# Two-layer hybrid decoder trunk on one core: the feed-forward hidden blocks held in three parts of 8, 8 and 6 in place of two of 12 and 10

## The chip, the cores and the metric

The kernel runs on one core of one Trainium2 chip. The metric is the device time of one execution in microseconds (us). The engines are TensorE (PE for its matmuls, PEld for its weight loads), VectorE (DVE), ScalarE (ACT), GpSimd (POOL) and SyncE (SP, which issues the DMA transfers). Each has its own queue of instructions and runs it in order; they meet at semaphores.

## What is computed

Two layers over a prompt of 512 tokens and 8 single-token samples, 520 columns in all, with 1,024 features. Each layer is a feed-forward block, a mixer (convolution and stick-breaking attention in layer 0, a Mamba-2 scan in layer 1) and a second feed-forward block. The change touches only the four feed-forward blocks. Cut to these, the reference is:

```python
D_MODEL = 1024; D_FF = 2816
def swiglu_ffn(x, norm_w, w_gate, w_up, w_down):
    h = rmsnorm(x, norm_w)
    return (jax.nn.silu(h @ w_gate) * (h @ w_up)) @ w_down
for layer in range(DEPTH):            # DEPTH = 2
    xp = xp + 0.5 * swiglu_ffn(xp, *f1)
    ...                               # the mixer of this layer
    xp = xp + 0.5 * swiglu_ffn(xp, *f2)
```

## The kernel before

Features lie on the 128 partitions, tokens along the free dimension: `xT` is the residual in 8 blocks (`KB`) of 128 x 520. The 2,816 hidden features are 22 blocks of 128 (`NF`). All products keep float32 precision by splitting each operand into a high part (rounded) and a low part (the rest) and adding three products: high by high, high by low, low by high (`mm3`, L239). With 520 columns in two halves of 260, one block of 128 x 128 weights takes 6 matmuls.

All weights of the kernel pass through one numbered sequence of **slots**. A slot has up to 2,048 columns of weights: for one hidden block the 8 gate and 8 up blocks, or for one of the 8 output blocks (`KB`) of the down product as many 128-column blocks as the part has hidden blocks. `raw`, `wh` and `wl` hold two slots each. For slot n, SyncE loads `raw` (L202) when the low half of slot n - 2 is made; ScalarE makes the high half `wh` (`split_hi`, L212) when the load has landed and slot n - 2 has been used (semaphore `w_used`); VectorE makes the low half `wl` (`split_lo`, L216) after that; TensorE waits for it (`w_ready`). ScalarE and VectorE issue the split of slot n + 1 at the head of their work for slot n.

A feed-forward block runs through `FPARTS`, two parts of 12 and 10 hidden blocks. For each part there is a phase "f" and a phase "d":

- Phase f, one slot for a hidden block: gate and up products; then VectorE scales both by the norm (L678, L680), ScalarE takes the SiLU (L530), VectorE multiplies (L684), ScalarE makes `hid_h` (L532) and VectorE `hid_l` (L687). These two buffers are as long as the longest part (`FA`).
- Phase d, 8 slots: each sums one output block over the part's hidden blocks in PSUM; VectorE adds half of it into `xT` (L691). The first slot of a phase d waits for each hidden block in turn (`hid_in`).

Only in the last part, as soon as an output block of `xT` is final, the next norm is prepared: ScalarE makes its high part `hh` (L277), VectorE the low part `hl` (L281), GpSimd sums the squares (L272, L274). In the fourth feed-forward block there is no next product; ScalarE scales `xT` into `hf` (L544), TensorE transposes it (L619, L621) behind the slot that follows, and ScalarE copies the result out (L552, L553). The mean of squares over the features is a matmul behind the first slot, or the first half of it, of the next stage (L289); the root (L295) and the reciprocal (L299) follow.

The phases are hardware loops whose body is two slots, u = 0 and u = 1. How many columns are split for the slot ahead is fixed for each of the two:

```python
def ahead(kind, part, u):
    return FPARTS[part][1] * P if kind == "d" and u == 0 else 2048
```

So the split that is issued at an even slot of a phase d covers the part's columns, and the one at an odd slot always 2,048.

Of the kernel before, what the change touches and what calls it, by code (L numbers as in the profile page):

```python
# [43 lines left out]
def bass_trunk(nc, d, o):  # L44
# [5 lines left out]
    KB = DM // P  # L50
    DFF = d["ffn1_gate"].shape[2]
    NF = DFF // P
    FA = (NF // 2 + 1) // 2 * 2
    FPARTS = [(0, FA), (FA, NF - FA)]
    NTT = T // P
    CCH = d["conv_a_w"].shape[2]
    CW = d["conv_a_w"].shape[1]
# [12 lines left out]
    assert PAGE == P and MN == P and HD == CCH == 4 * P and GB == 4 and MP == DH == 64 and KB == 8 and H2 % 2 == 0  # L70


    NS_FFN = NF + 2 * KB
    NS_A = 10 + 4
    M_ORDER = [("dt", 0, 0)] + [("x", 0, q) for q in range(3)]
    for g in range(MG):
# [11 lines left out]
    with ExitStack() as top:  # L88
# [86 lines left out]

        def ffn_parts(f, i, p):

            if i < FA:
                return ffn_f(f, i, p)
            if i < FA + KB:  # L180
                return ffn_d(f, 0, i - FA, p)
            if i < NF + KB:
                return ffn_f(f, i - KB, p)
            return ffn_d(f, 1, i - NF - KB, p)

        def ffn_f(f, F, p):
            w, l = FFN_W[f]
# [236 lines left out]
        def stage_ffn(f):  # L424
# [3 lines left out]
            with ExitStack() as st:  # L428
# [39 lines left out]
                        slot(t, 1)  # L468

                def is_end(kind, part):  # L470
                    return f == 3 and kind == "d" and part == 1

                def ahead(kind, part, u):

# [32 lines left out]
                @block.gpsimd  # L507
                def _(pool):

                    s0 = NF + KB  # L510
                    norm_zero(pool, ni + 1)
                    with pool.Fori(0, KB - int(f == 3)) as j:
                        pool.wait_ge(slot_out, S0 + s0 + 3 + j)
                        norm_sum(pool, ni + 1, j)

                @block.scalar
                def _(act):
                    for phase in phases:
                        kind, part, s0, iters = phase
                        f0, nf = FPARTS[part]  # L520

                        def slot(t, u):
                            n = N0 + s0 + u
                            if not is_last(kind, part, t, u):
                                split_hi(act, n + 1 + 2 * t, (n + 1) % 2, (n + 1) // 2 + t, ahead(kind, part, u))
                            if n == N0 and isinstance(t, int):
                                norm_root(act, ni, mean_bank)
                            if kind == "f":
                                act.wait_ge(g_scaled, H0 + f0 + u + 1 + 2 * t)
                                act.activation(gact[:, u, :], gact[:, u, :], ACT.Silu).then_inc(silu_done, 1)  # L530
                                act.wait_ge(hid_done, H0 + f0 + u + 1 + 2 * t)
                                act.activation(hid_h[:, u + 2 * t, :], hidf[:, u, :], ACT.Copy)\  # L532
                                    .then_inc(hid_hi, 1)
                            elif part == 1 and next_col is not None:
                                act.wait_ge(slot_out, S0 + s0 + u + 3 + 2 * t)
                                norm_split_hi(act, next_col, u + 2 * t)
                            elif is_end(kind, part):
                                j = u + 2 * t
                                act.wait_ge(slot_out, S0 + s0 + j + 3)
                                if j == KB - 1:  # L540
                                    act.activation(gact[:, 0, :], xT[:, j, :], ACT.Square).then_inc(fin["fin_sq"], 1)
                                if j >= 2:
                                    act.wait_ge(fin["fin_tr"], j - 1)
                                act.activation(hf[:, j % 2, :], xT[:, j, :], ACT.Copy, scale=vec[:, fcol + j:fcol + j + 1])\  # L544
                                    .then_inc(norm_hi, 1)
                                if j >= 1:
                                    token_copy(j - 1)

                        def token_copy(j):

                            act.wait_ge(fin["fin_tr"], j + 1)
                            act.activation(yout[:, 0:NTT, j * P:(j + 1) * P], tok_ps(j), ACT.Copy)  # L552
                            act.activation(yout[0:B, NTT, j * P:(j + 1) * P], PS[0:B, tok_bank(j) + 1, 0:P], ACT.Copy)\  # L553
                                .then_inc(fin["fin_cp"], 1)

                        run(act, phase, slot)
                    if f == 3:
                        act.wait_ge(norm_ms, 7)
                        act.activation(sdev[:, 0:NTT], PS[:, mean_out, 0:NTT], ACT.Sqrt, bias=epst[:, 0:1])
                        act.activation(sdev[0:B, NTT:NTT + 1], PS[0:B, mean_out, NTT:NTT + 1], ACT.Sqrt,  # L560
                                       bias=epst[0:B, 0:1]).then_inc(norm_sd, 1)
                        act.wait_ge(norm_rs, 7)
                        for t in (2, 3):
                            act.activation(yout[:, t, 0:DM - P], yout[:, t, 0:DM - P], ACT.Copy,
                                           scale=rstd[:, t:t + 1]).then_inc(fin["fin_cp"], 1)
                        act.wait_ge(fin["fin_tr"], KB)
                        act.activation(yout[0:B, NTT, 0:DM - P], yout[0:B, NTT, 0:DM - P], ACT.Copy,
                                       scale=rstd[0:B, NTT:NTT + 1])
                        act.activation(yout[0:B, NTT, lastk], PS[0:B, tok_bank(KB - 1) + 1, 0:P], ACT.Copy,
                                       scale=rstd[0:B, NTT:NTT + 1]).then_inc(fin["fin_cp"], 1)  # L570
# [81 lines left out]
                def _(dve):  # L652
                    if f == 0:
                        dve.sem_inc(slot_out, 2)
                    for phase in phases:
# [3 lines left out]
                        def slot(t, u):  # L659
                            n = N0 + s0 + u  # L660
                            if not is_last(kind, part, t, u):
                                split_lo(dve, n + 1 + 2 * t, (n + 1) % 2, ahead(kind, part, u))
                            if n == N0 and isinstance(t, int):
                                norm_rstd(dve, ni)
                            b = 4 * (n % 2)
                            dve.wait_ge(w_used, n + 3 + 2 * t)
                            if n == N0 and isinstance(t, int) and f == 1:
                                dve.wait_ge(stored, 32)
                                dve.wait_ge(SA["kv_out"], 80)
                            if n == N0 and isinstance(t, int) and f == 3:  # L670
                                dve.wait_ge(stored, 16 * stores_before)
                                dve.wait_ge(SM["ho_st"], 16 * MG)
                                for i in range(4):
                                    dve.wait_ge(SM[f"ms_st{i}"], 16 * MG * B // 4)
                            if kind == "f":
                                i = H0 + f0 + u + 1 + 2 * t
                                r = halves(rstd[:, :])
                                dve.tensor_tensor(halves(gact[:, u, :]), PS[:, b:b + 2, 0:H2], r, ALU.mult)\  # L678
                                    .then_inc(g_scaled, 1)
                                dve.tensor_tensor(halves(hidf[:, u, :]), PS[:, b + 2:b + 4, 0:H2], r, ALU.mult)\  # L680
                                    .then_inc(up_scaled, 1)
                                dve.wait_ge(up_scaled, i)
                                dve.wait_ge(silu_done, i)
                                dve.tensor_tensor(hidf[:, u, :], hidf[:, u, :], gact[:, u, :], ALU.mult)\  # L684
                                    .then_inc(hid_done, 1)
                                dve.wait_ge(hid_hi, i)
                                dve.tensor_tensor(hid_l[:, u + 2 * t, :], hidf[:, u, :],  # L687
                                                  hid_h[:, u + 2 * t, :].bitcast(F32),
                                                  ALU.subtract).then_inc(slot_out, 1)
                            else:  # L690
                                dve.scalar_tensor_tensor(  # L691
                                    out=halves(xT[:, u + 2 * t, :]), in0=PS[:, b:b + 2, 0:H2], scalar=0.5,
                                    in1=halves(xT[:, u + 2 * t, :]), op0=ALU.mult, op1=ALU.add)\
                                    .then_inc(slot_out, 1)
                                if part == 1 and next_col is not None:
                                    norm_split_lo(dve, ni + 1, next_col, u + 2 * t)
                        run(dve, phase, slot)
                    if f == 3:
# [1698 lines left out]
```

## Time and profile before

| what | value |
| --- | --- |
| median of 3 runs | 2532.5 us (2532.11 to 2532.87) |
| profiled execution | 2535.86 us, its span 2534.1 us |
| PE busy | 2364.5 us, 93% of the span |
| DVE, ACT, POOL busy | 1316.2, 782.6, 475.4 us |
| mean granted TensorE clock | 0.963 of full speed |
| feed-forward blocks, between the first and the last | about 31 to 420, 807 to 1193, 1193 to 1574 and 2123 to 2521 us |

The table's busy times are averages over stages of different kinds. The feed-forward blocks take some 1,550 us; the two mixers lie at 420 to 807 and 1574 to 2123 us. Matmuls are pipelined, so that their times overlap in the list: one of 260 columns is shown with 0.28 us, while the next one starts 0.12 us later.

### The profile page before, as it was taken

How to read it: one execution, taken by the hardware profiler on the slowest of the kernel's cores; microseconds unless marked ns; L12 is line 12 of the kernel's file. 1: busy time of each engine (PE TensorE's matmuls, PEld its weight loads, DVE VectorE, ACT ScalarE, POOL GpSimd, SP SyncE). 2: the span in 40 equal slices, each digit the busy share in tenths (PEclk: the TensorE clock that was granted, in tenths of full speed). 3: DMA queues.
4: the chain of work that ended last, by engine and by line, in shares of the span. 5: the costliest groups of instructions: out<-in, count | busy, mean ns of one | idle time of the engine just before them, and what ended most of it. 6: DMA issues, size and time to landing. Idle time of an engine off the chain costs nothing.

```text
span 2534.1 us, 45882 instructions
## 1 busy us (share of the span) xinstructions
PE 2364.5 (93%) x19297; PEld 2262.5 (89%) x19297; DVE 1316.2 (52%) x1393; ACT 782.6 (31%) x917; POOL 475.4 (19%) x353
## 2 busy tenths in 40 slices
PE   6999999986889999999999999989898978999998
PEld 6999999873559999999999999979797857999998
DVE  4443445767664443345443345777777757443442
ACT  4221222215442222223222223443433323221223
POOL 2000002683213000003000003051525264000002
PEclk9999999986898999999999999999999998999999
DMA  4323325562522333324323323333333322323322
GB/s 120 98 81 104 83 78 171 150 199 68 167 84 67 83 85 97 95 69 118 85 80 103 89 75 105 87 106 99 96 109 92 96 84 78 95 75 108 88 75 76
DMA packets 411834, 248.19 MB, mean 98 GB/s; under 512 B 11634, under 2 KB 386778, under 8 KB 411664
## 3 DMA queue, kind: packets, MB, share of 16 engines
q1 hardware_dynamic: 411255, 246.28, 34.1%
q8 instruction: 89, 1.46, 0.3%
q14 instruction: 30, 0.25, 0.0%
q10 hardware_dynamic: 460, 0.20, 0.0%
HBM read 232.48 MB, written 14.61 MB: 98 GB/s over the span
## 4 chain that ended last, share of the span: by engine, by line
PE 77%; DVE 10%; ACT 5%; POOL 4%; issue 3%; DMA 1%; SPq 0%; ACTq 0%; POOLq 0%; DVEq 0%
PE PS L239 68%; POOL prod L910 2%; PE PS L1128 2%; DVE xcs L2113 1%; PE PS L1074 1%; DVE wl L216 1%; ACT wh L212 1%; DVE cbuf L1309 1%; PE PS L1918 1%; PE PS L1007 1%; PE PS L1018 1%; DVE xcs L2295 1%; DVE hl L281 1%; DVE grs L2197 1%; PE PS L1822 1%
## 5 line engine op out<-in xcount | busy, mean ns | idle before, releaser
L239 PE MATMUL PS<-hh,wh 128*128 128x260 f32 x3792 | 774.9, 286 | 26.0 <-DVE hl L281 12.9
L239 PE MATMUL PS<-hh,wl 128*128 128x260 f32 x3792 | 768.4, 284 | 0.0
L239 PE MATMUL PS<-hl,wh 128*128 128x260 f32 x3792 | 768.0, 284 | 0.0
L239 PEld LDWEIGHTS PS<-hh,wh 128*128 128x128 f32 x3792 | 589.5, 190 | 37.8 <-issue 30.6
L239 PEld LDWEIGHTS PS<-hh,wl 128*128 128x128 f32 x3792 | 588.8, 190 | 0.2
L239 PEld LDWEIGHTS PS<-hl,wh 128*128 128x128 f32 x3792 | 588.2, 190 | 0.2
L216 DVE TENSOR_TENSOR wl<-raw,wh 128x2048 fp32r<-128x2048 f32 (+2 forms) x195 | 449.3, 2304 | 217.1 <-ACT wh L212 217.0
L212 ACT ACTIVATE wh<-raw 128x2048 fp32r<-128x2048 f32 (+2 forms) x195 | 354.7, 1819 | 300.2 <-PE PS L239 266.0
L272 POOL TENSOR_TENSOR sqr<-xT 128x520 f32 (+1 forms) x47 | 51.6, 1098 | 1498.8 <-DVE xT L691 1417.5
L239 PE MATMUL PS<-hid_l,wh 128*128 128x260 f32 x1408 | 283.6, 283 | 0.0
L239 PE MATMUL PS<-hid_h,wl 128*128 128x260 f32 x1408 | 283.3, 282 | 0.0
L239 PE MATMUL PS<-hid_h,wh 128*128 128x260 f32 x1408 | 283.2, 282 | 0.0
L678 DVE TENSOR_TENSOR gact<-PS,rstd 128x520 f32<-128x520 f32 x88 | 61.6, 700 | 387.9 <-PE PS L239 387.9
L530 ACT ACTIVATE gact<-gact 128x520 f32<-128x520 f32 x88 | 56.2, 638 | 656.3 <-DVE gact L678 656.3
L239 PEld LDWEIGHTS PS<-hid_h,wh 128*128 128x128 f32 x1408 | 217.0, 188 | 0.0
L239 PEld LDWEIGHTS PS<-hid_h,wl 128*128 128x128 f32 x1408 | 216.7, 188 | 0.0
L239 PEld LDWEIGHTS PS<-hid_l,wh 128*128 128x128 f32 x1408 | 216.6, 188 | 0.0
L691 DVE SCALAR_TENSOR_TENSOR xT<-PS,xT 128x520 f32 (+1 forms) x64 | 44.8, 700 | 209.2 <-PE PS L239 209.2
L1696 POOL TENSOR_TENSOR ms_t<-xdt,bcs 128x512 f32<-128x512 f32 x32 | 48.1, 1502 | 310.7 <-DMA bcs<-brow 277.4
L687 DVE TENSOR_TENSOR hid_l<-hidf,hid_h 128x520 f32 (+1 forms) x88 | 61.7, 701 | 80.2 <-ACT hid_h L532 80.2
L1309 DVE SCALAR_TENSOR_TENSOR cbuf<-uA,cwv,cbuf 128x512 f32<-128x512 f32 x90 | 83.3, 926 | 2.7
L532 ACT ACTIVATE hid_h<-hidf 128x520 f32 (+1 forms) x88 | 56.3, 639 | 81.5 <-DVE hidf L684 81.5
(304 smaller groups left out, 2439.8 us busy)
## 6 DMA issues: line engine op xcount, KB each, us to landing
raw<-in_ffn_gate_dram SPq DMA_DIRECT2D x88, 512.0 KB, 3.9
raw<-in_ffn_up_dram SPq DMA_DIRECT2D x88, 512.0 KB, 5.2
raw<-in_ffn_down_dram SPq DMA_DIRECT2D x64, 384.0 KB, 4.1
raw<-in_ffn_down_dram SPq DMA_DIRECT2D x64, 320.0 KB, 3.6
raw<-in_m_in_proj_dram SPq DMA_DIRECT2D x40, 512.0 KB, 5.3
page<-in_cache_sb_v_dram SPq DMA_DIRECT2D x48, 256.0 KB, 3.0
raw<-in_ab_in_proj_dram SPq DMA_DIRECT2D x20, 512.0 KB, 5.6
ms_b<-in_state_ssm_dram SPq DMA_DIRECT2D x32, 256.0 KB, 3.0
```

The source lines that it names most:

```text
L212: act.activation(wh[:, p, 0:cols], raw[:, p, 0:cols], ACT.Copy).then_inc(w_hi, 1)
L216: dve.tensor_tensor(wl[:, p, 0:cols], raw[:, p, 0:cols], wh[:, p, 0:cols].bitcast(F32), ALU.subtract).then_inc(w_ready, 1)
L239: ins = pe.matmul(out, x[:, k0, c:c + m], y[:, k, half * H2:(half + 1) * H2], start=k == 0 and a == 0, stop=k == nk - 1 and a == 2)
L272: pool.tensor_tensor(sqr[:, :], xT[:, j, :], xT[:, j, :], ALU.mult).then_inc(norm_sq, 1)
L530: act.activation(gact[:, u, :], gact[:, u, :], ACT.Silu).then_inc(silu_done, 1)
L532: act.activation(hid_h[:, u + 2 * t, :], hidf[:, u, :], ACT.Copy)\
L678: dve.tensor_tensor(halves(gact[:, u, :]), PS[:, b:b + 2, 0:H2], r, ALU.mult)\
L687: dve.tensor_tensor(hid_l[:, u + 2 * t, :], hidf[:, u, :], hid_h[:, u + 2 * t, :].bitcast(F32), ALU.subtract).then_inc(slot_out, 1)
L910: pool.tensor_tensor(prod[:, i % 2, :], kplace[(b % 2) * NPG + pg], qb[:, b % 2, :], ALU.mult)\
L1128: ins = pe.matmul(PS[:, 2 * j + h, 0:H2], x[:, n % 2, (j * KB + k) * P:(j * KB + k + 1) * P], y[:, k, h * H2:(h + 1) * H2], start=first an ...
L1309: ch(dve.scalar_tensor_tensor(out=out, in0=uA[:, c, w:w + T], scalar=col, in1=out, op0=ALU.mult, op1=ALU.add))
L1696: pool.tensor_tensor(t, col(xdt, b), bc, ALU.mult).then_inc(S["g_chain"], 1)
```

## The change

The hidden blocks are held in three parts of 8, 8 and 6. `hid_h` and `hid_l` shrink from 12 to 8 blocks. Each feed-forward block has 22 + 3 x 8 = 46 slots in place of 38; the number of matmuls and of bytes that are loaded for it is the same, and each output block is added into `xT` three times in place of two. The preparation of the next norm stays in the last part, which now has 6 blocks.

```diff
-    FA = (NF // 2 + 1) // 2 * 2
-    FPARTS = [(0, FA), (FA, NF - FA)]
+    FA = (NF + 5) // 6 * 2
+    FPARTS = [(0, FA), (FA, FA), (2 * FA, NF - 2 * FA)]
+    LAST = len(FPARTS) - 1
...
-    NS_FFN = NF + 2 * KB
+    NS_FFN = NF + len(FPARTS) * KB
...
-            if i < FA:
-                return ffn_f(f, i, p)
-            if i < FA + KB:
-                return ffn_d(f, 0, i - FA, p)
-            if i < NF + KB:
-                return ffn_f(f, i - KB, p)
-            return ffn_d(f, 1, i - NF - KB, p)
+            for part, (f0, nf) in enumerate(FPARTS):
+                if i < nf:
+                    return ffn_f(f, f0 + i, p)
+                if i < nf + KB:
+                    return ffn_d(f, part, i - nf, p)
+                i -= nf + KB
...
-                    return f == 3 and kind == "d" and part == 1
+                    return f == 3 and kind == "d" and part == LAST
...
-                    s0 = NF + KB
+                    s0 = NS_FFN - KB
...
-                            elif part == 1 and next_col is not None:
+                            elif part == LAST and next_col is not None:
...
-                                if part == 1 and next_col is not None:
+                                if part == LAST and next_col is not None:
```

On VectorE, the loop of the last down product of the first feed-forward block (its body is two slots; `wl` is the low half of the weights of the slot ahead, `hl` the low part of the next norm) reads before:

```order
L216 TENSOR_TENSOR wl<-raw,wh 128x1280 [waits w_hi]
L666 REGISTER_ALU
L691 ISA [waits w_used]
L691 SCALAR_TENSOR_TENSOR xT<-PS,xT 128x520
L280 REGISTER_ALU
L281 ISA [waits norm_hi]
L281 SCALAR_TENSOR_TENSOR hl<-xT,vec,hh 128x520
L216 TENSOR_TENSOR wl<-raw,wh 128x2048 [waits w_hi]
L666 REGISTER_ALU
L691 ISA [waits w_used]
L691 SCALAR_TENSOR_TENSOR xT<-PS,xT 128x520
```

and now:

```order
L216 TENSOR_TENSOR wl<-raw,wh 128x768 [waits w_hi]
L666 REGISTER_ALU
L691 ISA [waits w_used]
L691 SCALAR_TENSOR_TENSOR xT<-PS,xT 128x520
L280 REGISTER_ALU
L281 ISA [waits norm_hi]
L281 SCALAR_TENSOR_TENSOR hl<-xT,vec,hh 128x520
L216 TENSOR_TENSOR wl<-raw,wh 128x2048 [waits w_hi]
L666 REGISTER_ALU
L691 ISA [waits w_used]
L691 SCALAR_TENSOR_TENSOR xT<-PS,xT 128x520
```

The order is the same; the first split is cut from 1,280 to 768 columns, the second one is 2,048 columns wide in both.

On ScalarE, the same loop (`wh` is the high half of the weights of the slot ahead, `hh` the high part of the next norm) reads before:

```order
L212 ACTIVATE wh<-raw 128x1280 [waits w_used]
L535 REGISTER_ALU
L277 ISA [waits slot_out]
L277 REGISTER_ALU
L277 ACTIVATE hh<-xT,vec 128x520
L210 ISA
L212 ACTIVATE wh<-raw 128x2048 [waits w_used,landed0]
```

and now:

```order
L212 ACTIVATE wh<-raw 128x768 [waits w_used]
L535 REGISTER_ALU
L277 ISA [waits slot_out]
L277 REGISTER_ALU
L277 ACTIVATE hh<-xT,vec 128x520
L210 ISA
L212 ACTIVATE wh<-raw 128x2048 [waits w_used,landed0]
```

Here too only the width of the first split differs, and the norm's part stands ahead of the second split in both.

## Rows read from the trace of the kernel before

**Rows 1.** The page's busy times; one stretch: length, busy time by engine, clock, DMA, GB/s.

```profile
PE 2364.5 (93%) x19297; PEld 2262.5 (89%) x19297; DVE 1316.2 (52%) x1393; ACT 782.6 (31%) x917; POOL 475.4 (19%) x353
...
818.00:1198.00 380.00, 380.00 (x3167) 379.97 (x3166) 164.06 (x151) 102.59 (x93) 22.43 (x17) 1.00 0.33 91
```

**Rows 2.** The chain at the first mixer's start, in order of time: start, length, what.

```profile
412.96 7.18 PE PS L239 x60
420.14 0.89 PE PS L289 x4
```

**Rows 3.** PE's instructions in order of time: first matmuls of down slots 0 and 1.

```profile
1135.09 0.40 PE L239 MATMUL PS<-hid_h,wh 128*128 128x260 f32 x2
...
1142.30 0.40 PE L239 MATMUL PS<-hid_h,wh 128*128 128x260 f32 x2
```

**Rows 4.** DVE's instructions there, last part of the second feed-forward block.

```profile
1138.41 0.70 DVE L687 TENSOR_TENSOR hid_l<-hidf,hid_h 128x520 f32 x1 [0.95 <-ACT hid_h L532]
1139.44 1.49 DVE L216 TENSOR_TENSOR wl<-raw,wh 128x1280 fp32r<-128x1280 f32 x1 [0.33 <-ACT wh L212]
1142.61 0.70 DVE L691 SCALAR_TENSOR_TENSOR xT<-PS,xT 128x520 f32 x1 [1.68 <-PE PS L239]
...
1146.13 2.43 DVE L216 TENSOR_TENSOR wl<-raw,wh 128x2048 fp32r<-128x2048 f32 x1 [0.90 <-ACT wh L212]
...
1152.68 2.26 DVE L216 TENSOR_TENSOR wl<-raw,wh 128x1280 fp32r<-128x1280 f32 x1 [0.26 <-ACT wh L212]
```

**Rows 5.** ACT's instructions there.

```profile
1138.15 1.26 ACT L212 ACTIVATE wh<-raw 128x1280 fp32r<-128x1280 f32 x1
...
1144.19 1.90 ACT L212 ACTIVATE wh<-raw 128x2048 fp32r<-128x2048 f32 x1
```

**Rows 6.** POOL's sum of squares there.

```profile
1151.91 1.68 POOL L274 TENSOR_TENSOR ssum<-ssum,sqr 128x520 f32<-128x520 f32 x1
```

**Rows 7.** DVE's instructions in the first part's down product, second feed-forward block.

```profile
959.73 0.70 DVE L691 SCALAR_TENSOR_TENSOR xT<-PS,xT 128x520 f32 x1 [2.46 <-PE PS L239]
961.55 2.29 DVE L216 TENSOR_TENSOR wl<-raw,wh 128x2048 fp32r<-128x2048 f32 x1 [1.13 <-ACT wh L212]
```

**Rows 8.** The chain ahead of the kernel's first slot: the time from VectorE's end.

```profile
29.96 0.14 issue
```

**Rows 9.** The chain in the last feed-forward block: the transposes between two down slots.

```profile
2489.68 0.11 PE PS L619
2489.79 0.44 PE PS L621 x4
```

**Rows 10.** DVE's instructions in the last feed-forward block's last part.

```profile
2467.03 0.70 DVE L691 SCALAR_TENSOR_TENSOR xT<-PS,xT 128x520 f32<-128x520 f32 x1 [1.57 <-PE PS L239]
2470.34 2.29 DVE L216 TENSOR_TENSOR wl<-raw,wh 128x2048 fp32r<-128x2048 f32 x1 [2.60 <-ACT wh L212]
...
2481.97 0.70 DVE L691 SCALAR_TENSOR_TENSOR xT<-PS,xT 128x520 f32<-128x520 f32 x1 [2.95 <-PE PS L239]
2485.91 2.29 DVE L216 TENSOR_TENSOR wl<-raw,wh 128x2048 fp32r<-128x2048 f32 x1 [3.24 <-ACT wh L212]
```

**Rows 11.** PE's first matmuls after three gaps in the mixers; idle time before in brackets.

```profile
497.90 0.70 PE L239 MATMUL PS<-hh,wh 128*128 128x260 f32 x2 [2.08 <-DVE vbuf L1354]
514.03 0.47 PE L239 MATMUL PS<-hh,wh 128*128 128x260 f32 x2 [1.79 <-DVE kT L1354]
2065.99 0.50 PE L239 MATMUL PS<-hh,wh 128*128 128x260 f32 x2 [2.28 <-DVE xcs L2323]
```

**Rows 12.** Stretches behind these gaps; columns as in rows 1, the clock third from last.

```profile
498.00:501.00 3.00, 3.00 (x15) 3.00 (x16) 1.75 (x3) 1.20 (x3) 3.00 (x3) 0.50 0.56 158
515.50:518.50 3.00, 3.00 (x16) 3.00 (x16) 1.62 (x3) 2.14 (x2) 3.00 (x3) 0.51 0.42 114
2066.00:2070.00 4.00, 4.00 (x33) 4.00 (x34) 1.00 (x2) 0.76 (x1) 3.84 (x3) 1.00 0.31 95
```

**Rows 13.** DMA issues by line: count, KB each, median us to landing.

```profile
raw<-in_ffn_up_dram SPq DMA_DIRECT2D x88, 512.0 KB, 5.2
```

## The prediction

> **What bounds the kernel now.** I read the busy shares first, then the stretches, then the chain, then the engines around one handover. TensorE is busy 93% of the span, and in the stretch 818 to 1198 us, which is one whole feed-forward block, it is busy 380.00 us of 380.00 at a granted clock of 1.00 (2.4 GHz) with 3,167 matmuls [rows 1]: 0.120 us for one, no gap. So in the feed-forward blocks the span is the number of matmuls, and whatever opens a gap on TensorE there lengthens the kernel by as much; nothing that is taken off another engine shortens it. The number of matmuls is not changed: 22 blocks times 8 outputs in either split. A gain has no source here, so the question is whether the new parts open gaps.
>
> A slot on TensorE lasts its matmuls. Gate/up: 96, 11.52 us. Down over 12, 10, 8 and 6 blocks: 72, 60, 48 and 36 matmuls, 8.64, 7.20, 5.76 and 4.32 us. The 10-block slot is in the trace: down slot 0 starts at 1135.09 and slot 1 at 1142.30 [rows 3]. There are two buffers of split weights, so those of slot n + 2 can be made only when slot n has ended: the high half on ScalarE, then the low half on VectorE. Slot n + 1 has to be at least as long as this refill, or TensorE waits. Before, it is; the new slots of 4.32 us have to be held against it.
>
> **The refill in the last part.** Take slot 0 as ended at 1142.30 [rows 3]. VectorE adds the result into xT from 1142.61, 0.31 us later; ScalarE first scales xT for the next norm and then starts the 2,048-column high half at 1144.19, for 1.90 us [rows 5]; VectorE starts the low half at 1146.13 and takes 2.43 us, to 1148.56 [rows 4]. That is 6.26 us after the slot ended. Before, slot 1 covered it with 7.20 us, 0.94 us to spare. With 6 blocks slot 1 lasts 4.32 us, and 1.94 us stick out. It is so for every even slot: the odd pass of the loop always splits 2,048 columns, though a down slot of 6 blocks needs 768; only the other pass is cut to 768. Moreover VectorE's queue is in order: the addition for slot 1 now stands behind the late low half. The time that the write to the wait of TensorE needs after an engine's end is 0.14 us in the first slot of the kernel [rows 8]; I take 0.1.
>
> Step by step, with time 0 where TensorE takes up the last down product. Its sixth block needs the last hid_l, which VectorE finished at 1138.41 + 0.70 = 1139.11, that is at 4.02 [rows 3, 4]; five blocks last 3.60, so TensorE waits to 4.12 and slot 0 ends at 4.84. The odd slot 1: ScalarE begins its high half at 1138.15, or 3.06 [rows 5]; 1.90 us for 2,048 and 1.26 for 1,280 columns [rows 5] give 0.83 for 768, an estimate; the low half, 2.29 for 2,048 [rows 7] and 1.49 for 1,280 [rows 4], gives 0.96, and starts after hid_l at 4.02: 4.98, so slot 1 starts at 5.08 in place of 4.32. Slot 2 starts 4.84 + 6.26 + 0.1 = 11.20 in place of 8.64, and ends at 15.52. Slot 3: VectorE adds slot 1 from 11.1, GpSimd sums squares meanwhile. A split of 1,280 columns that ran beside GpSimd took 2.26 us in place of 1.49 [rows 4, 6], so the 768-column half ends between 14.7 and 15.7, just about when slot 2 does: nothing, or up to 0.3 us, which the next even slot swallows since it hangs on the end of slot 2 alone. Then each pair of slots repeats 4.32 + 6.36 = 10.68 us in place of 8.64: slot 4 at 21.88, slot 6 at 32.56, and the first slot of the next stage, whose split comes in the same way, at 43.24 in place of 34.56. **8.68 us** for each of the first three feed-forward blocks, 26.0 in all. Nothing gives it back after: the mixer's first slot is followed on TensorE by the mean and by the root and reciprocal that all wait for it [rows 2], and between the two middle feed-forward blocks TensorE has no gap.
>
> **The last feed-forward block** has no next norm but transposes to the output: 0.11 + 0.44 us of TensorE after each slot from the second on [rows 9]. The refill there: low half from 2485.91 to 2488.20, 6.23 us after the addition at 2481.97 began; for the first pair, which has no token copy in it, 2472.63 less 2467.03, 5.60 [rows 10]. With 0.31 before and 0.1 behind: 6.64 and 6.01. Slot 2 starts at 4.84 + 6.01 = 10.85, slots 4 and 6 each 4.32 + 6.64 = 10.96 later, slot 6 at 32.77; slot 7 follows after 4.32 + 0.55 and ends at 41.96. Without waits it would end at 8 x 4.32 + 6 x 0.55 = 37.86. **4.1 us.**
>
> **The two parts of 8 blocks** cost nothing by the same account. Away from the last part the refill has no norm in it: the addition starts at 959.73, 0.31 after its slot's end, and the 2,048-column low half ends at 961.55 + 2.29 = 963.84 [rows 7], 4.42 after the slot's end, against a slot of 5.76. At the change to down, the eighth block needs hid_l at 5.04 and has it at 4.02; slot 1 needs its 1,024 columns at 5.76 and has them at about 4.13 + 1.23 = 5.36. With the handover 0.3 us are left; if they are not, it is 0.1 or 0.2 eight times. The eight more additions into xT in each feed-forward block (0.70 us each) lie in VectorE's idle time and the loads keep their bytes. The first load of the next stage is issued when the low half of slot 6 is done, 6.2 us before its split; the later of its two transfers lands 5.2 us after its issue [rows 13]: it fits narrowly, and may cost some tenths three times.
>
> Sum so far: 26.0 + 4.1 = **30.1 us**.
>
> **The clock.** The new gaps are about 1.8 us once and 2.0 us three times in each of three blocks; the last block's are 0.9 to 1.2. What such a gap does to the clock the trace shows from both sides. After gaps of 2.08 and 1.79 us the matmuls went on [rows 11], and the granted clock fell to 0.50 (1.2 GHz) at once or a microsecond later, for some 3 us; after one of 2.28 us it stayed at 1.00 [rows 11, 12]. Three microseconds at half clock held 15 or 16 matmuls where 4.0 at full clock held 33 [rows 12], so some 9 or 10 were lost, 1.2 us; with the edges of the stretch I take 1.4, an estimate. It would lie in the even slot on whose end the next refill hangs, so it counts in full. I take four of the nine gaps of 2.0 us, 5.6 us, since the rows go either way; the ends are none, 0, and all twelve, 16.8.
>
> The Trainium skill (TensorE: Matmul & The Clock Gate, section Why this matters for your kernels) warns only of idle gaps longer than these; by it the clock stays and the sum remains 30.1 us. The two rows after 2.08 and 1.79 us speak against it, the one after 2.28 us for it.
>
> **Forecast**: 30.1 + 5.6 = 35.7 us. The span of the profiled execution, 2534.1, becomes 2569.8; the median of the runs is 1.6 below that span, so 2532.5 + 35.7 = 2568.2 us, 1.4% slower.
>
> **Rivals.**
> A. The same waits, but the clock never falls: 2532.5 + 30.1 = 2562.6. For it: dense matmuls on both sides of each gap, and the 2.28 us gap; against it the other two.
> B. Every gap from 1.8 us on drops the clock: 2562.6 + 16.8 = 2579.4. Against it the 2.28 us gap.
> C. The wait in front of the two mixers is given back there, since VectorE and ScalarE lead at their starts: 4.1 us less than the forecast, 2564.1. Against it: TensorE's first slot stands ahead of the mean [rows 2].
> D. Not slower. VectorE and ScalarE would make the halves of the slot after next before the norm work of the slot just ended, so that the refill is the 4.42 of the earlier parts, 4.52 with the handover. Then an even slot sticks out 0.2 us: about 1.4 us in each of three blocks and 0.8 in the last, 5.0 us, 2537.5, the edge of no change; it decides at a refill of 4.3 us. Against it: both queues are in order, and the rows of the order have the addition and the norm's low half ahead of the next split.
>
> **How the numbers follow.** A measurement of this kernel tells about 0.2% (5 us) from no change. Forecast 0.57, A 0.23, B 0.08, C 0.06, D 0.03; 0.03 for a cost that I don't see. Slower in all but D and half of the rest. The range runs from 2558, which is A with C's 4.1 us off, to 2582, which is B with some tenths for the loads and the 8-block parts.
>
> **What would show it.** Right: gaps of about 2 us on TensorE ahead of down slots 2, 4 and 6 and of the next stage's first slot, ended by VectorE's low half of the split, only in the part of 6 blocks; none in the parts of 8; even slots starting 10.7 us apart, or 12 where the clock reads 0.50; the last block's gaps near 1 us. Wrong: 2,048-column splits that end in time, a gap in the 8-block parts, a gap ended by a DMA, or a feed-forward block that is not some 9 us longer than 380 plus its losses of clock.

## The result and the profile after

The changed kernel takes 2565.1 us in the median (2563.2 to 2569.4, 4 runs) against 2532.3 us before (2529.0 to 2532.9, 4 runs): a ratio of 1.0135, interval 1.0117 to 1.0152. That is 32.8 us more. Forecast were 35.7 us more, 2568.2 us, with a range from 2558 to 2582.

The gaps stand where the working had them. These are TensorE's first matmuls behind a gap in the second and the last feed-forward block of the changed kernel (columns as in [rows 3], the idle time ahead of it and what ended it in brackets; in the kernel before there is no gap at either place):

```profile
1165.38 0.51 PE L239 MATMUL PS<-hid_h,wh 128*128 128x260 f32 x2 [0.35 <-DVE hid_l L687]
1172.59 0.50 PE L239 MATMUL PS<-hid_h,wh 128*128 128x260 f32 x2 [1.79 <-DVE wl L216]
1183.34 0.51 PE L239 MATMUL PS<-hid_h,wh 128*128 128x260 f32 x2 [1.67 <-DVE wl L216]
1194.13 0.50 PE L239 MATMUL PS<-hid_h,wh 128*128 128x260 f32 x2 [1.73 <-DVE wl L216]
1204.83 0.51 PE L239 MATMUL PS<-hh,wh 128*128 128x260 f32 x2 [1.64 <-DVE wl L216]
...
2516.81 0.51 PE L239 MATMUL PS<-hid_h,wh 128*128 128x260 f32 x2 [0.66 <-DVE wl L216]
2527.68 0.51 PE L239 MATMUL PS<-hid_h,wh 128*128 128x260 f32 x2 [0.90 <-DVE wl L216]
2538.56 0.50 PE L239 MATMUL PS<-hid_h,wh 128*128 128x260 f32 x2 [0.90 <-DVE wl L216]
```

The first row is the sixth hidden block of down slot 0, which waits for `hid_l`. The next three are slots 2, 4 and 6, and the fifth is the next stage's first slot: these four wait for the low half `wl`, as do the last three, which are slots 2, 4 and 6 of the fourth block. Even slots start 10.75, 10.79 and 10.70 us apart; without waits it would be 8.64. The list gives a gap from the modelled end of the last matmul, so a step of 2.1 us in the starts is shown as 1.7. In the parts of 8 blocks there is no gap.

VectorE in the same place, the rows that answer to [rows 4]:

```profile
1165.24 0.95 DVE L216 TENSOR_TENSOR wl<-raw,wh 128x768 fp32r<-128x768 f32 x1
1166.52 0.70 DVE L691 SCALAR_TENSOR_TENSOR xT<-PS,xT 128x520 f32 x1 [0.33 <-PE PS L239]
1168.38 0.76 DVE L281 SCALAR_TENSOR_TENSOR hl<-xT,vec,hh  x1 [1.16 <-ACT hh L277]
1170.03 2.43 DVE L216 TENSOR_TENSOR wl<-raw,wh 128x2048 fp32r<-128x2048 f32 x1 [0.89 <-ACT wh L212]
1172.38 0.69 DVE L691 SCALAR_TENSOR_TENSOR xT<-PS,xT 128x520 f32 x1
...
1174.89 2.06 DVE L216 TENSOR_TENSOR wl<-raw,wh 128x768 fp32r<-128x768 f32 x1
```

The addition of slot 0 starts at 1166.52 and the 2,048-column low half for slot 2 ends at 1170.03 + 2.43 = 1172.46. That is 5.94 us, as before (1142.61 to 1148.56 in [rows 4] is 5.95), only that the slot beside it is now 4.32 us long. TensorE goes on at 1172.59. The addition of slot 1, at 1172.38, has no idle time ahead of it: it stood behind that low half.

### The profile page after: what moved, and what is told of

Read it like the earlier page. It is cut to its first block, busy times and chain, and to the rows that moved or that the text cites. A ratio compares the mean times of both kernels' runs of the same rounds, so it can differ in the third digit from the quotient of the medians.

```text
span 2561.5 us, 46554 instructions
## 1 busy us (share of the span) xinstructions
PE 2373.4 (93%) x19297; PEld 2270.6 (89%) x19297; DVE 1378.9 (54%) x1457; ACT 816.0 (32%) x949; POOL 476.1 (19%) x353
## 4 chain that ended last, share of the span: by engine, by line
PE 74%; DVE 11%; ACT 6%; POOL 4%; issue 3%; DMA 1%; SPq 0%; ACTq 0%; DVEq 0%; POOLq 0%
PE PS L239 66%; DVE wl L216 2%; POOL prod L910 2%; ACT wh L212 2%; PE PS L1128 2%; DVE cbuf L1309 1%; DVE xcs L2113 1%; PE PS L1074 1%; PE PS L1918 1%; PE PS L1007 1%; DVE xcs L2295 1%; PE PS L1018 1%; DVE grs L2197 1%; POOL ms_b L1698 0%; PE PS L1822 0%
## 5 line engine op out<-in xcount | busy, mean ns | idle before, releaser
L239 PE MATMUL PS<-hh,wh 128*128 128x260 f32 x3792 | 776.8, 286 | 30.9 <-DVE hl L281 12.9
L216 DVE TENSOR_TENSOR wl<-raw,wh 128x2048 fp32r<-128x2048 f32 (+2 forms) x227 | 492.6, 2170 | 225.6 <-ACT wh L212 224.6
L212 ACT ACTIVATE wh<-raw 128x2048 fp32r<-128x2048 f32 (+2 forms) x227 | 388.5, 1712 | 340.4 <-PE PS L239 306.7
L691 DVE SCALAR_TENSOR_TENSOR xT<-PS,xT 128x520 f32 (+1 forms) x96 | 67.0, 698 | 157.3 <-PE PS L239 157.3
```

The lines of the kernel that those rows point to most:

```text
L212: act.activation(wh[:, p, 0:cols], raw[:, p, 0:cols], ACT.Copy).then_inc(w_hi, 1)
L216: dve.tensor_tensor(wl[:, p, 0:cols], raw[:, p, 0:cols], wh[:, p, 0:cols].bitcast(F32), ALU.subtract).then_inc(w_ready, 1)
L239: ins = pe.matmul(out, x[:, k0, c:c + m], y[:, k, half * H2:(half + 1) * H2], start=k == 0 and a == 0, stop=k == nk - 1 and a == 2)
L691: dve.scalar_tensor_tensor(out=halves(xT[:, u + 2 * t, :]), in0=PS[:, b:b + 2, 0:H2], scalar=0.5, in1=halves(xT[:, u + 2 * t, :]), op0=ALU ...
```

## The experiments

Five of the seven kernels below change only the feed-forward blocks' parts, splits or the place of the next norm's work; their medians are compared with those of the kernel before as it ran beside them. The last two are repetitions.

**Two parts, the last one short.** If the short last part is the cause and not the number of parts, two parts of 16 and 6 must cost the same.

```diff
-    FA = (NF + 5) // 6 * 2
-    FPARTS = [(0, FA), (FA, FA), (2 * FA, NF - 2 * FA)]
+    FA = 16
+    FPARTS = [(0, 16), (16, 6)]
```

> Two parts of 16 and 6 blocks. Theory (the refill of the split weights, 6.26 us with the next norm's work in it, against down slots of 4.32 us in the last part): the same gaps as with 8, 8 and 6, 1.7 to 1.9 us of idle TensorE ahead of slots 2, 4, 6 and of the next stage's first slot, 0.7 to 0.9 us in the last block; 28 to 36 us over the kernel before, 2560 to 2569 us. Rival (the third part, with its own change from gate/up to down and its own loop, is what costs): two parts as before, so no gaps and about 2532 us.

2568.9 us against 2531.2 us: ratio 1.015 (1.0133 to 1.0167), 37.7 us more, where 28 to 36 were expected and the three parts cost 32.8. TensorE's first matmuls behind a gap in its second feed-forward block:

```profile
1170.81 0.51 PE L239 MATMUL PS<-hid_h,wh 128*128 128x260 f32 x2 [0.34 <-DVE hid_l L687]
1178.02 0.51 PE L239 MATMUL PS<-hid_h,wh 128*128 128x260 f32 x2 [1.74 <-DVE wl L216]
1190.35 0.49 PE L239 MATMUL PS<-hid_h,wh 128*128 128x260 f32 x2 [1.89 <-DVE wl L216]
1201.14 0.51 PE L239 MATMUL PS<-hid_h,wh 128*128 128x260 f32 x2 [1.71 <-DVE wl L216]
1211.86 0.50 PE L239 MATMUL PS<-hh,wh 128*128 128x260 f32 x2 [1.66 <-DVE wl L216]
```

The same five gaps, so they need no third part. The step of 12.33 us after slot 2 (1178.02 to 1190.35) holds a fall of the granted clock, one of three in this profile; without the three the last parts of the four blocks are some 31 us longer, as in the changed kernel.

**The same number of parts, the last one long.** Parts of 6, 6 and 10: two short parts, but without the next norm's work in them.

```diff
-    FA = (NF + 5) // 6 * 2
-    FPARTS = [(0, FA), (FA, FA), (2 * FA, NF - 2 * FA)]
+    FA = 10
+    FPARTS = [(0, 6), (6, 6), (12, 10)]
```

> Three parts of 6, 6 and 10 blocks. Theory: in the last part a slot of 7.20 us covers the refill of 6.26, no gap; in the two parts of 6 the refill has no norm work in it and takes 4.4 to 4.5 us against 4.32, so gaps of at most 0.2 us ahead of even slots, and 0.35 us for the last hidden block at each change: about 1.3 us a part, 8 to 11 us in all, 2540 to 2543 us. Rival (the third part costs, or short slots by themselves): about 2565 us or more, since two of the parts are short.

2558.4 us against 2531.2 us, ratio 1.0114 (1.0097 to 1.0131): 27 us more and not 8 to 11. The last part has no gap, as the theory wanted. But each short part took 3.1 to 3.9 us too long. About half of that, 1.4 to 2.2 us, lies in a place that the expectation had taken for almost free: ahead of the first gate/up slot of the part that follows. The rest is the wait for the last `hid_l` (some 0.7 us) and small steps ahead of slots 2, 4 and 6. TensorE, VectorE, SyncE's queue and ScalarE there, in the first feed-forward block:

```profile
140.35 0.50 PE L239 MATMUL PS<-hh,wh 128*128 128x260 f32 x2 [1.29 <-DVE wl L216]
...
127.73 2.29 DVE L216 TENSOR_TENSOR wl<-raw,wh 128x2048 fp32r<-128x2048 f32 x1 [1.13 <-ACT wh L212]
137.92 2.29 DVE L216 TENSOR_TENSOR wl<-raw,wh 128x2048 fp32r<-128x2048 f32 x1 [2.33 <-ACT wh L212]
...
130.19 0.37 SPq L202 DMA_DIRECT2D raw<-in_ffn_gate_dram  x1
130.66 0.54 SPq L202 DMA_DIRECT2D raw<-in_ffn_up_dram  x1
...
135.97 1.92 ACT L212 ACTIVATE wh<-raw 128x2048 fp32r<-128x2048 f32 x1 [5.02 <-DMA raw<-in_ffn_up_dram]
```

Read backwards: TensorE's slot waits for the low half at 137.92; that for ScalarE's high half at 135.97; and that for the load of the `up` columns, issued at 130.66. The load could not be issued sooner, since its buffer came free with the 2,048-column low half of down slot 6, which ended at 127.73 + 2.29 = 130.02. From the issue at 130.19 to TensorE at 140.35 the chain takes 10.2 us; the two slots of 4.32 that lie beside it are 8.6. The width of the split costs twice here: in the refill, and in the load that waits for the wide low half. The eight short parts take 37.7 (this one, 102.69 to 140.35) to 38.4 us where 34.56 is nominal; together that is 27 us, the whole loss.

**The changed kernel with the width cut.** Parts of 8, 8 and 6; in the last part each split covers 768 columns, except the last one, which is for the next stage. The loop is written out on ScalarE and VectorE so that a pass can have its own width. By the theory most of the loss goes; were GpSimd's sharing with VectorE the cause, it would stay. Left out are the lines that hand `t` to `ahead` and call `run_split` in place of `run`.

```diff
-                def ahead(kind, part, u):
+                def ahead(kind, part, u, t=None):
+                    if kind == "d" and (u == 0 or (isinstance(t, int) and t < KB // 2 - 1)):
+                        return FPARTS[part][1] * P
+                    return 2048
-                    return FPARTS[part][1] * P if kind == "d" and u == 0 else 2048
...
+                def run_split(eng, phase, slot):
+                    kind, part, s0, iters = phase
+                    if kind == "d" and part == LAST:
+                        for j in range(2 * iters):
+                            slot(j // 2, j % 2)
+                        return
+                    run(eng, phase, slot)
```

> 8, 8 and 6, and in the last part each split is only as wide as the slot ahead needs, 768 columns, but for the last one, 2,048 for the next stage. Theory: the refill of a 768-column slot ends about 5.0 us after the slot (addition 0.33 after its end, low half 4.57 after that, as at the odd slots of the changed kernel, 0.1 to TensorE), 0.7 us over the slot; 0.34 us a slot, 2.0 in the part, and 2.0 still ahead of the next stage, 0.5 at the change to down: 4.5 us in each of three blocks and 0.5 in the last, 14 us, 2546 us. Rival (GpSimd's sum of squares, beside which VectorE stands still, sets the refill and not the width): gaps stay near 1.8 us, 2562 us or more.

2542.8 us, ratio 1.0049 (1.0032 to 1.0066): of the 33 us some 11.6 are left. TensorE and VectorE in the second feed-forward block:

```profile
1167.54 0.51 PE L239 MATMUL PS<-hid_h,wh 128*128 128x260 f32 x2 [0.26 <-DVE wl L216]
1176.85 0.51 PE L239 MATMUL PS<-hid_h,wh 128*128 128x260 f32 x2 [0.26 <-DVE wl L216]
1186.17 0.51 PE L239 MATMUL PS<-hid_h,wh 128*128 128x260 f32 x2 [0.32 <-DVE wl L216]
1196.75 0.51 PE L239 MATMUL PS<-hh,wh 128*128 128x260 f32 x2 [1.55 <-DVE wl L216]
...
1172.17 0.70 DVE L700 SCALAR_TENSOR_TENSOR xT<-PS,xT 128x520 f32<-128x520 f32 x1 [0.31 <-PE PS L239]
...
1174.67 2.05 DVE L216 TENSOR_TENSOR wl<-raw,wh 128x768 fp32r<-128x768 f32 x1
```

Even slots now start 9.31 and 9.32 us apart in place of 10.7, where 8.64 is nominal; the gap ahead of the next stage, whose split stays 2,048 wide, is nearly as before (1.55 us, in the changed kernel 1.64). So the width of the odd pass's split carries most of the loss. That the loop is written out is not what helps: in the fourth block it was so already in the changed kernel, with gaps of 0.66 to 0.90 us ahead of slots 2, 4 and 6, and with the narrow split there is none. What is left within the part of the second block comes with the norm's work ahead of the split and with GpSimd beside it: from the addition (line L700 here) to the end of the low half it is 4.55 us (1172.17 to 1176.72), and of these the low half takes 2.05 us, nearly as long as the 1,280-column one of [rows 4], where 0.95 is its time alone.

**And the next norm's work put behind.** As the last kernel; besides, the high and low parts of the norm for one output block are made after the split that follows, so that the refill has nothing in front of it but the addition.

```diff
 (ScalarE)
-                            elif part == 1 and next_col is not None:
-                                act.wait_ge(slot_out, S0 + s0 + u + 3 + 2 * t)
-                                norm_split_hi(act, next_col, u + 2 * t)
+                            elif part == LAST and next_col is not None:
+                                j = u + 2 * t
+                                for i in ([j - 1] if j else []) + ([j] if j == KB - 1 else []):
+                                    act.wait_ge(slot_out, S0 + s0 + i + 3)
+                                    norm_split_hi(act, next_col, i)
 (VectorE)
+                            if kind == "d" and part == LAST and next_col is not None and u + 2 * t:
+                                norm_split_lo(dve, ni + 1, next_col, u + 2 * t - 1)
                             dve.wait_ge(w_used, n + 3 + 2 * t)
```

> As split_narrow, and in the last part of the first three feed-forward blocks ScalarE and VectorE make the split of the slot after next ahead of the next norm's parts of the slot just ended. Theory: a refill of 768 columns then ends some 2.5 us after its slot, the one for the next stage (2,048 columns) 4.5 us, 0.2 us over; with 0.5 us at the change to down 0.7 us in each of three blocks and 0.5 in the last, under 4 us, 2533 to 2537 us. Rival (the norm's work is only moved, and its lateness shows at the next stage's start, where TensorE waits for hl or for the mean of squares): the gaps ahead of slots 2, 4 and 6 go but 1 to 2 us return at each of three stage starts, 2538 to 2542 us.

2534.0 us, ratio 1.0013 (1.0002 to 1.0024): some 3 us more than before, at the edge of what can be told from no change. The second feed-forward block's last part, the stretch 1151 to 1195 us (columns as in [rows 1]), with VectorE and GpSimd in it (L704 is the addition here):

```profile
1151.00:1195.00 44.00, 43.59 (x357) 42.95 (x357) 31.32 (x30) 17.90 (x22) 28.57 (x17) 1.00 0.42 117
...
1165.67 0.70 DVE L704 SCALAR_TENSOR_TENSOR xT<-PS,xT 128x520 f32<-128x520 f32 x1 [0.96 <-PE PS L239]
1166.61 0.96 DVE L216 TENSOR_TENSOR wl<-raw,wh 128x768 fp32r<-128x768 f32 x1 [0.24 <-ACT wh L212]
1167.48 1.55 DVE L281 SCALAR_TENSOR_TENSOR hl<-xT,vec,hh 128x520 fp32r<-128x520 f32 x1
...
1166.62 1.85 POOL L272 TENSOR_TENSOR sqr<-xT 128x520 f32 x1 [0.76 <-DVE xT L704]
```

From the addition's start to the end of the low half it is now 1.90 us, where the changed kernel has 5.94. TensorE is idle 0.41 us in 44, nearly all of it at the last `hid_l`. GpSimd makes and sums its squares in this stretch too. The split still lies beside its first operation, but it starts first (1166.61 against 1166.62) and keeps its 0.96 us; the operation takes 1.85 us, in the changed kernel 1.05, and the norm's low part behind it 1.55, there 0.76. With the width and the order changed the three parts cost next to nothing: each last part of the first three blocks is still 1.0 us longer than its matmuls (1151.76 to 1187.33, 35.57 against 34.56). They bring nothing either, since TensorE had no gap to give back.

**Short parts ahead, the width cut there.** Parts of 6, 6 and 10, all down products with splits as wide as the part. If the load that waits for the wide low half is the cause of the three_6_6_10 loss, that loss must go.

```diff
 (to the changed widths and run_split above)
-    FA = (NF + 5) // 6 * 2
-    FPARTS = [(0, FA), (FA, FA), (2 * FA, NF - 2 * FA)]
+    FA = 10
+    FPARTS = [(0, 6), (6, 6), (12, 10)]
-                    if kind == "d" and part == LAST:
+                    if kind == "d":
```

> Parts of 6, 6 and 10 as in three_6_6_10, and in all down products each split is only as wide as the slot ahead needs (768 or 1,280 columns), but for the last one ahead of a gate/up slot. Theory after the miss of three_6_6_10: there the load of the next part's first gate/up slot (1 MB) could be issued only when the 2,048-column split of down slot 6 was done, 4.5 us after slot 4, and landed some 5.8 us later, after the end of slot 6; with 768 columns it is issued 2.4 us earlier, lands in time, and the gaps of 1.3 to 2.0 us ahead of that slot go to 0.1 to 0.2 us, as do the small ones between pairs. Left: 0.45 us for the last hidden block and 0.2 us at the end of each of eight short parts, 5 us, 2536 us. Rival (the DMA rate itself bounds the short parts, or the short slots by something else): the gaps stay above 1 us, 2545 to 2558 us.

2540.6 us against 2530.4 us, ratio 1.0034 (1.0024 to 1.0045): 10.2 us in place of 27.2. The same places as above, the first gate/up slot after the first short part:

```profile
139.01 0.51 PE L239 MATMUL PS<-hh,wh 128*128 128x260 f32 x2 [0.15 <-DVE wl L216]
...
126.88 0.96 DVE L216 TENSOR_TENSOR wl<-raw,wh 128x768 fp32r<-128x768 f32 x1 [0.24 <-ACT wh L212]
...
128.01 0.37 SPq L202 DMA_DIRECT2D raw<-in_ffn_gate_dram  x1
128.48 0.53 SPq L202 DMA_DIRECT2D raw<-in_ffn_up_dram  x1
...
134.64 1.92 ACT L212 ACTIVATE wh<-raw 128x2048 fp32r<-128x2048 f32 x1 [3.47 <-PE PS L239]
```

The load is issued 2.2 us sooner (128.01 in place of 130.19, with slot 6 at 130.06 and 130.15), and ScalarE now waits for TensorE and no longer for the DMA. The gap went from 1.29 to 0.15. Expected were 2536: each short part still takes 35.6 us (103.44 to 139.01) where 34.56 is nominal. 0.45 of that is a step at the last `hid_l`, 0.31 the step at the gate/up slot, and the rest lies in steps too small to name; the expectation was 0.4 us short for each of the eight.

**Both kernels again.** In the changed kernel's profile the attention mixer is 7.3 us shorter than in the profile of before, though the change does not touch it: from the marker after the mixer's first slot to the next feed-forward block 370.3 us (441.86 to 812.20) against 377.6 (430.19 to 807.82). Does this belong to the kernel, or to the one execution?

> The kernel before, unchanged, for a second profile. The first profile's attention mixer, from the first wait of TensorE in it to the second feed-forward block, took 377.6 us, that of the changed kernel 370.3 and those of the four experiments 370 to 374 us. If the 377.6 was chance (waits for cache pages), this one lies near 371 to 374 us; if it belongs to the kernel before, near 377 us. No gap of TensorE in the feed-forward blocks beyond their starts.

> The changed kernel, unchanged, for a second profile. The gaps of 1.7 to 1.9 us and those of 0.7 to 0.9 us in the last block in the same places within 0.1 us, since they are sums of fixed durations; the granted clock falling after some of the gaps, two of twelve in the first profile, not necessarily the same ones; if the falls hang on the place in the program they are the same two.

The unchanged kernels, one profiled execution each: 2538.8 us for before, 2559.8 for the changed one. The gaps of the changed kernel stand where they stood, within 0.1 us but for those next behind a fall of the clock; the clock fell once, and not at one of the two places of the first profile. The mixer takes 378.6 us in the one (431.34 to 809.96) and 369.6 in the other (440.60 to 810.16), and 370.5 to 374.0 in the profiles of the five experiments. So the long mixer comes with the kernel before, in profiled executions. The chain of waits shows what differs, before first, then the changed kernel (start, length, what):

```profile
679.84 5.19 DMA page<-in_cache_sb_v_dram
...
686.59 4.56 PE PS L1018 x8
```

```profile
688.82 3.82 DMA page<-in_cache_sb_v_dram
...
693.85 2.35 PE PS L1018 x8
```

And the stretches behind it (columns as in [rows 1]) of before and of the changed kernel:

```profile
688.00:692.00 4.00, 4.00 (x12) 2.35 (x10) 0.00 (x0) 0.00 (x0) 0.00 (x0) 0.50 0.79 242
```

```profile
692.70:696.00 3.30, 3.22 (x56) 2.17 (x56) 3.19 (x4) 0.25 (x1) 1.09 (x1) 1.00 0.79 258
```

Before, TensorE waits 3.19 us for a page of the cache, and the granted clock stands at 0.50 (1.2 GHz) for some 10 us after it (686 to 696); in the changed kernel the same wait is 0.52 us and the clock stays at 1.00. The mixer of the changed kernel begins some 11.7 us later and its loads lie otherwise; why the page comes sooner there was not tried. Nor can be seen how often the executions without a profile have this wait: the two profiled ones of before, 2535.9 and 2538.8 us, lie 4 to 8 us above the medians of before (2530.4 to 2532.3). The medians' difference of 32.8 us agrees with the feed-forward blocks' own sum below and not with the 27.4 us by which the two profiled spans differ. The profiled execution of norm_behind, whose mixer is a short one, took 2533.0 us and so was not slower than its median of 2534.0, while those of before were. That the mixer's gain is mostly absent without a profile is what this suggests, not what it shows.

## Why the prediction was right

Direction, size and place came as forecast. By its steps:

- **The bound.** The number of matmuls is 19,297 in both; TensorE's busy time hardly moved from [rows 1]:

```profile
PE 2373.4 (93%) x19297; PEld 2270.6 (89%) x19297; DVE 1378.9 (54%) x1457; ACT 816.0 (32%) x949; POOL 476.1 (19%) x353
```

VectorE's 63 us more of work, 32 additions and 32 more low halves, cost nothing by themselves; what cost is where they stand.

- **The refill of 6.26 us against a slot of 4.32.** Even slots 10.75, 10.79 and 10.70 us apart against 10.68 in the working. Slot 0 to slot 2 took 11.29 (1161.30 to 1172.59) against 11.20. The last part of the second block took 43.53 us (1161.30 to 1204.83) in place of 34.56, so 8.97 more where 8.68 were summed: 0.3 us under, in steps of 0.02 to 0.1 at each hand-over.
- **hid_l and the narrow split of slot 1.** Both small waits are there: the sixth block's, and slot 1 some 0.15 us late. The 768-column low half, estimated from wider ones at 0.96 us, took 0.95. Beside GpSimd it took 2.06, the upper end of the working, and ended at 1176.95, just as slot 2 did: no gap.
- **The last block.** 41.80 us (2506.07 to 2547.87) against 41.96 summed, so 3.9 us where 4.1 were forecast.
- **The parts of 8** have no gap. The load for the next stage, which the working had as a narrow fit that may cost some tenths, cost nothing: ScalarE's high half for it starts at 1200.43, right behind its work before. That such a fit can fail shows at another place, in three_6_6_10, where the load is issued 2.2 us later than in narrow_6_6_10.
- **Waits of TensorE**, by what ended them, in the changed kernel (us in total, times, longest):

```profile
PE PS L239 <- DVE wl L216: 21.5, 14, 1.9
...
PE PS L239 <- DVE hid_l L687: 1.4, 4, 0.4
```

The 14 waits are the three even slots of four blocks (12) and two of the three starts of a next stage; the third one, at 425.81, is listed with 1.85 us and no releaser. The other row is the sixth hidden block, once in each of the four blocks. No gap there is ended by a DMA.

- **The clock, the step that was mis-sized.** Four of nine gaps at 1.4 us were assumed, 5.6 us. The price was about right: from an even slot after which the clock fell to the next gap's end it is 12.28 us (413.53 to 425.81) or 12.31 (1563.06 to 1575.37), some 1.55 more than for the others. The number was too high: two falls in this profile, one in after_again, three in two_16_6, six in the 36 gaps of that kind (twelve in each profile). The three stretches below are of the changed kernel, the first and the third with a fall to 0.50 (1.2 GHz) in a part of it, the second without:

```profile
413.50:416.50 3.00, 2.97 (x15) 2.98 (x16) 1.87 (x3) 1.47 (x2) 2.16 (x2) 0.59 0.61 174
1172.00:1176.00 4.00, 3.41 (x28) 3.42 (x29) 2.85 (x4) 1.47 (x2) 2.60 (x2) 1.00 0.35 99
1563.00:1566.00 3.00, 2.94 (x18) 2.95 (x19) 1.86 (x3) 1.47 (x2) 2.13 (x2) 0.72 0.45 131
```

So 1.6 to 3.1 us in place of 5.6. The truth lies between the forecast and rival A.

- **The sum.** The last parts of the four blocks were 34.0 us longer in this profile, 30.9 of it without the clock (30.1 summed), 3.1 of it the two falls. The medians say 32.8. The forecast's 35.7 is over by 2.9: the clock by some 2.5 to 4, against some 1 us that the hand-overs were under. The medians alone could not have told this: their interval is 29.6 to 38.5 us and holds the forecast as well as rival A. The waits and the clock are read from the traces.
- **Rivals.** B (all gaps drop the clock) falls with 6 of 36. C (the waits ahead of the mixers are given back) falls: from the attention mixer's first slot to its marker 16.05 us (425.81 to 441.86), before 15.94 (414.25 to 430.19); at the Mamba mixer 11.76 (1596.88 to 1608.64), before 11.73 (1573.76 to 1585.49). D needs what norm_behind does; the changed kernel does not do it.

The Trainium skill (TensorE: Matmul & The Clock Gate, section Why this matters for your kernels) speaks only of idle gaps longer than these 1.6 to 1.9 us. It held for 30 of the 36 gaps; after the other six the clock fell all the same.

Which parts of the cause are shown: that the number of parts isn't it (two_16_6), that the width of the odd pass's split carries most of it (split_narrow), and that the rest hangs on the norm's work ahead of the split (norm_behind, which changes its place and nothing else against split_narrow). How much of this rest is the norm's work itself and how much the split's meeting with GpSimd, in which the new place lets the split go first, was not told apart. By an estimate from split_narrow's rows the meeting alone could do it within the part: the low half loses 1.10 us in each slot there, and a pair of slots is 0.67 us too long. None of the kernels is faster than before.

## What to carry to other kernels

With two buffers a slot has to be at least as long as the whole refill of the other one: the result's way out, everything that stands ahead of the split in the two queues, and the split at its full width. Before cutting work into shorter slots, compare that chain with the shortest slot, the last pass and the change to the next stage included, and cut constants that were sized for long slots (here a width of 2,048 where 768 do). A load that is released by such a step is late by the same width: its issue, too, belongs in the sum.

## What the hardware showed

**The clock falls after gaps of under 2 us, and not always at the same place.** Gaps that look alike ended differently. In the changed kernel's first profile and in its second (first two rows, then the next two), the first row of each pair is an even slot behind which the clock fell:

```profile
1563.06 0.50 PE L239 MATMUL PS<-hid_h,wh 128*128 128x260 f32 x2 [1.79 <-DVE wl L216]
1575.37 0.51 PE L239 MATMUL PS<-hid_h,wh 128*128 128x260 f32 x2 [1.88 <-DVE wl L216]
```

```profile
390.74 0.51 PE L239 MATMUL PS<-hid_h,wh 128*128 128x260 f32 x2 [1.80 <-DVE wl L216]
403.03 0.50 PE L239 MATMUL PS<-hid_h,wh 128*128 128x260 f32 x2 [1.89 <-DVE wl L216]
```

12.31 and 12.29 us apart, where their like are 10.7; the gap of 1.79 at 1172.59 was followed by no fall. All six falls came behind one of the 27 gaps ahead of a down slot. None came behind the nine gaps ahead of a next stage, nor behind the eight ahead of a gate/up slot in three_6_6_10, though these reach 2.04 us. Six cases are too few to call that a rule, and what decides it in a single case stays open.

**VectorE beside GpSimd.** A 768-column low half takes 0.95 us alone and 2.06 beside GpSimd's sum of squares, nearly as long as the 1,280-column one there ([rows 4], 2.26). What it loses is not a share of its own time but, nearly, the time for which the two overlap. The sums that lie beside VectorE's rows of the changed kernel above:

```profile
1168.62 1.69 POOL L274 TENSOR_TENSOR ssum<-ssum,sqr 128x520 f32<-128x520 f32 x1
...
1174.46 1.68 POOL L274 TENSOR_TENSOR ssum<-ssum,sqr 128x520 f32<-128x520 f32 x1
```

The 2,048-column half at 1170.03 overlaps the first for 0.28 us and takes 2.43 in place of 2.29; the 768-column half at 1174.89 overlaps the second for 1.25 us and loses 1.11. The 1,280-column half of [rows 4] overlaps the sum of [rows 6] for 0.91 us and loses 0.77. In all three GpSimd's operation had started first. So the wide split of the changed kernel owes 0.14 us to GpSimd, and the rest of its length is its own.
